# Expert weights in rows of 16 KB a partition, gate and up read with a step of four columns

### What does this kernel compute?

```python
h2 = modulate(rms_norm(x, norm2_g), sh2[:, None], sc2[:, None])      # modulate: h * (1 + scale) + shift, by feature
# router: group and expert logits = h2 @ w_group, h2 @ w_expert; the top two experts of the best group
def run(args):                                                        # block of tokens of one expert
    xblk, e = args
    return (jax.nn.silu(xblk @ w_gate[e]) * (xblk @ w_up[e])) @ w_down[e]
# w_gate, w_up: [32, 1024, 512]; w_down: [32, 512, 1024]
x = x + g2[:, None] * sum over the token's two experts of weight * run(...)
```

### What was edited?

The three weight loads of a block take eight (gate, up) or four (down) consecutive rows of the matrix to a partition, one contiguous run of 16 KB. So feature f lies on partition f // 8 of chunk f mod 8, and hidden unit h on partition h // 4 of part h mod 4. To match, ScalarE writes the normalised tile with its features permuted, the router's weights are loaded in that order, and the scale and shift columns are permuted once in the setup by two small matmuls and four VectorE steps ahead of them. TensorE reads gate and up for strip q of the hidden units as every fourth column from q on, where it read 128 columns in a row. The extra block's loads of gate and up are one run of 16 KB a partition too, and its down weights come as 12 KB and 4 KB.

```diff
         def moe_load(eng, expert, slot, wait_used=None):
...
-                eng.dma_start(dst, A[src][ds(expert, 1)].rearrange("a (k p) c -> p (a k) c", p=P)
+                eng.dma_start(dst.rearrange("p k c -> p (k c)"), expert_rows(src, expert).rearrange("p k c -> p (k c)")
                               ).then_inc(moe_in[slot][n], 16)
...
+        def expert_rows(src, expert):
+
+            return A[src][ds(expert, 1)].rearrange("a (p k) c -> p (a k) c", p=P)
...
-            sp.dma_start(wr[:, :, :], A["w_route"].rearrange("(k p) c -> p k c", p=P)).then_inc(e_weights_in, 16)
+            sp.dma_start(wr.rearrange("p k c -> p (k c)"), A["w_route"].rearrange("(p k) c -> p (k c)", p=P)).then_inc(e_weights_in, 16)
...
+            pe.wait_ge(e_setup.sem, 7)
+            for n, spread in enumerate(spreads):
+                mm = pe.matmul(psum[4][:, KD * n:KD * (n + 1)], spread, places, start=True, stop=True)
+            mm.then_inc(grow_done, 1)
...
+            step(dve.tensor_reduce(eights, ident.rearrange("p (b c) -> p b c", c=8), AX.X, ALU.add))
+            step(dve.tensor_reduce(places, ident.rearrange("p (b c) -> p c b", c=8), AX.X, ALU.add))
+            shape = [P, KD, 16]
+            for spread, v in zip(spreads, (scale2[:, :], modc[:, 24:32, 0])):
+                step(dve.tensor_tensor(spread.rearrange("p (k b) -> p k b", k=KD), v.unsqueeze(2).to_broadcast(shape),
+                                       eights.unsqueeze(1).to_broadcast(shape), ALU.mult))
...
+            dve.wait_ge(grow_done, 5)
+            step(dve.tensor_copy(scale2[:, :], psum[4][:, 0:KD]))
+            step(dve.tensor_copy(modc[:, 24:32, 0], psum[4][:, KD:2 * KD]))
...
-            act.activation(xn2, x1[:, tile.slot], ACT.Copy, scale=estat[:, 3:4]).then_inc(n2_ready.sem, 1)
+
+            act.activation(xn2.rearrange("p (k q) -> p k q", k=KD), x1[:, tile.slot].rearrange("p (q k) -> p k q", k=KD),
+                           ACT.Copy, scale=estat[:, 3:4]).then_inc(n2_ready.sem, 1)
...
                         mm = pe.matmul(bank[r, 0:2 * P], xT[s][:, k, STRIP * c:STRIP * (c + 1)],
-                                       wgu[w][:, :, k, P * q:P * (q + 1)], start=(k == 0), stop=(k == KD - 1),
+                                       wgu[w][:, :, k].rearrange("p n (c q) -> p n q c", q=4)[:, :, q], start=(k == 0), stop=(k == KD - 1),
```

More of the change, by code:

```diff
@@ L1592, in build @@
         e_weights_in = sem("e_weights_in")
-        e_setup = Signal(sem("e_setup"), 0, 4)
+        e_setup = Signal(sem("e_setup"), 0, 10)
+        spreads = [h2T[:, 0], h2T[:, 1]]
+        eights, places = h2T[:, 2, 0:16], h2T[:, 2, 16:24]
         grow_done = sem("grow_done")
@@ L2056, in m_sync_over @@
             expert = sp.value_load(ctl[0:1, ds(k, 1)], min_val=0, max_val=EXPERTS - 1)
-            def rows(src):
-                return A[src][ds(expert, 1)].rearrange("a (k p) c -> p (a k) c", p=P)
             sp.wait_ge(over_up, k + (MOD_FIRST + 1))
-            sp.dma_start(wgu[2][:, 0], rows("w_gate")).then_inc(over_in[0], 16)
-            sp.dma_start(wgu[2][:, 1], rows("w_up")).then_inc(over_in[1], 16)
+            sp.dma_start(wgu[2][:, 0].rearrange("p k c -> p (k c)"), expert_rows("w_gate", expert).rearrange("p k c -> p (k c)")).then_inc(over_in[0], 16)
+            sp.dma_start(wgu[2][:, 1].rearrange("p k c -> p (k c)"), expert_rows("w_up", expert).rearrange("p k c -> p (k c)")).then_inc(over_in[1], 16)
             sp.wait_ge(over_down, k + (MOD_FIRST + 1))
-            sp.dma_start(over_w_down, rows("w_down")[:, 0:HB - 1]).then_inc(over_in[2], 16)
-            sp.dma_start(over_down_last.unsqueeze(1), rows("w_down")[:, HB - 1:HB]).then_inc(over_in[2], 16)
+            sp.dma_start(over_w_down, expert_rows("w_down", expert)[:, 0:HB - 1]).then_inc(over_in[2], 16)
+            sp.dma_start(over_down_last.unsqueeze(1), expert_rows("w_down", expert)[:, HB - 1:HB]).then_inc(over_in[2], 16)
         def m_fetch(pool, tile, over):
```

### Where does the old version spend its time?

One profiled execution on the slowest core, in us unless ns is written; L12 is line 12 of the kernel. 1 busy time (PEld: TensorE's weight loads), 2 busy tenths in 40 slices (PEclk: granted clock), 3 DMA queues, 4 the chain that ended last, 5 costly groups with the idle time before them and its releaser, 6 DMA issues.

```text
span 1874.6 us, 38837 instructions
## 1 busy us (share of the span) xinstructions
PE 1588.8 (85%) x15530; PEld 968.4 (52%) x15530; DVE 684.6 (37%) x1545; ACT 495.8 (26%) x1024; POOL 232.1 (12%) x369
## 2 busy tenths in 40 slices
PE   2899999999398888988886995599999999999940
PEld 1565555555266566666663553355555555555520
DVE  1223332233356656566542335522212122222216
ACT  2121211222256565555540111111111111111101
POOL 0022222222041110111010000000000000000005
PEclk7899999999699999999898997699999999999975
DMA  9411111111944222022128331199999999999858
GB/s 364 150 36 67 66 66 66 66 66 66 341 163 148 88 88 76 14 87 88 46 102 329 145 123 45 58 379 383 386 381 387 380 384 384 381 385 380 300 201 317
DMA packets 153559, 374.17 MB, mean 200 GB/s; under 512 B 7713, under 2 KB 31476, under 8 KB 151188
## 3 DMA queue, kind: packets, MB, share of 16 engines
q1 hardware_dynamic: 127380, 325.93, 47.0%
q10 hardware_dynamic: 20000, 25.57, 3.9%
q0 software_dynamic: 6112, 21.76, 3.6%
HBM read 321.46 MB, written 60.03 MB: 204 GB/s over the span
## 4 chain that ended last, share of the span: by engine, by line
PE 58%; DMA 20%; issue 12%; DVE 4%; ACT 3%; POOL 1%; SPq 1%; ACTq 0%; POOLq 0%; DVEq 0%
PE banks L567 18%; DMA arena<-w_up 17%; PE banks L2114 12%; PE banks L1176 5%; PE banks L1195 5%; PE banks L1138 4%; PE banks L2132 3%; PE banks L1126 2%; PE banks L1153 2%; ACT arena L1323 1%; PE banks L573 1%; DMA arena<-pack 1%; ACT arena L1332 1%; DMA arena<-expert_out,row_at 1%; DMA rowv<-rows 1%
## 5 line engine op out<-in xcount | busy, mean ns | idle before, releaser
L2114 PE MATMUL banks<-arena 128*32 128x256 f32 x6336 | 359.2, 383 | 40.8 <-DMA arena<-w_up 39.0
L567 PE MATMUL banks<-arena 128*128 128x512 f32 (+4 forms) x928 | 341.8, 524 | 5.9 <-DVE arena L552 5.9
L2114 PEld LDWEIGHTS banks<-arena 128*32 128x32 f32 x6336 | 204.6, 111 | 182.0 <-issue 57.0
L567 PEld LDWEIGHTS banks<-arena 128*128 128x128 f32 x928 | 173.9, 193 | 148.6 <-issue 108.1
L1323 ACT ACTIVATE arena<-banks,arena 128x1280 f32<-128x1280 f32 (+2 forms) x128 | 151.3, 1187 | 131.1 <-DVE arena L1395 112.3
L2132 PE MATMUL banks<-arena 128*32 128x256 f32 x3168 | 184.6, 381 | 0.0
L1395 DVE TENSOR_REDUCE arena<-banks 128x1 f32<-128x1280 f32 x96 | 140.0, 1487 | 79.0 <-PE banks L1126 66.4
L1176 PE MATMUL banks<-consts_sb,arena 128*128 128x128 f32 x792 | 127.5, 291 | 34.0 <-DVE arena L1312 11.7
L1332 ACT ACTIVATE arena<-banks 128x512 f32<-128x512 f32 (+1 forms) x220 | 109.7, 523 | 99.0 <-PE banks L1176 97.3
L2132 PEld LDWEIGHTS banks<-arena 128*32 128x32 f32 x3168 | 96.2, 110 | 64.4
L2173 ACT ACTIVATE arena<-banks 128x128 f32<-128x128 f32 x99 | 27.5, 278 | 374.4 <-PE banks L2114 374.2
(11 more groups left out here) (232 smaller groups left out, 1524.4 us busy)
## 6 DMA issues: line engine op xcount, KB each, us to landing
arena<-w_gate SPq DMA_DIRECT2D x31, 2048.0 KB, 20.1
arena<-w_up SPq DMA_DIRECT2D x31, 2048.0 KB, 24.7
arena<-w_down SPq DMA_DIRECT2D x30, 2048.0 KB, 22.7
arena<-w_mod SPq DMA_DIRECT2D x12, 2048.0 KB, 8.6
pack<-arena SPq DMA_DIRECT2D x8, 2432.0 KB, 8.2
expert_out<-arena ACTq DMA_DIRECT2D x132, 96.0 KB, 6.6
arena<-pack SPq DMA_DIRECT2D x8, 1408.0 KB, 10.9
arena<-tokens SPq DMA_DIRECT2D x19, 512.0 KB, 8.6
```

Source lines behind the costliest of these rows:

```text
L567: mm = pe.matmul(Z[zbank(tile, n)][:, 0:w], hT[tile.slot][:, k], w_in_sb[:, k, c:c + w], start=(k == 0), stop=(k == KD - 1))
L2114: mm = pe.matmul(bank[r, 0:2 * P], xT[s][:, k, STRIP * c:STRIP * (c + 1)], wgu[w][:, :, k, P * q:P * (q + 1)], start=(k == 0), stop=(k == ...
```

### What were the times without the change?

| | |
|---|---|
| median of 3 runs | 1888.52 us (1880.27 to 1894.41) |
| profiled execution | 1876.4 us, span 1874.6 us |
| TensorE matmul busy | 1588.8 us, 85% of the span |
| gate and up matmuls (L2114) | 359.2 us busy, of it the chain's 12% |
| down matmuls (L2132) | 184.6 us busy |
| chain: DMA of w_up | 17% of the span |
| HBM read, written | 321.46 MB, 60.03 MB |
| mean granted TensorE clock | 0.931 of 2.4 GHz |

### What was expected?

The prediction took the weight stream to set the blocks' pace, with TensorE's 17.39 us close below. Its sum was 1888.5 - 26 (stream) + 2 (setup), about 1864 us, range 1850 to 1900.

### What happened to the run time?

The edit cost 18.8% of the run time.

The changed kernel takes 2240.24 us (2235.63 to 2242.5, 4 runs) against 1884.72 us before: ratio 1.1876, 95% interval 1.1829 to 1.1923. That is 355.5 us more, slower by 19%, and far over the predicted range.

What follows compares the result with a forecast made beforehand.

Steps and rivals of the forecast that it cites:

- two limits lie close together: Expert blocks: TensorE needs 17.39 us a block, while the weight stream at 385 GB/s sets a pitch of 18.49 us.
- which is then the floor: Expert blocks: longer rows may bring the pitch under TensorE's 17.39 us, which then limits the block.
- The named risk: Gate and up read at 16-byte steps by four column groups: doubled element cost, over 10 us a block; one in five.
- the gain of 24 us: Whole kernel: 1888.5 us less 26 from the weight stream plus 2 for setup, about 1864 us.
- The gain in the stream: Expert blocks: longer rows cut the pitch to about 17.6 us, saving 22 to 26 us over 24 blocks.
- 420 GB/s for gate and up: Weight stream in the expert blocks: at this rate their 4.19 MB take 10.0 us instead of 10.9.
- The setup: Added setup: some six small VectorE steps and two matmuls with handshakes, about 2 us where on the path.

### Why was the prediction wrong?

The forecast was 1864 us, from a gain in the weight stream; the result is 2240.24 us. The main cause: TensorE reads gate and up with one fp32 element out of each 16 bytes, and that doubles the time of those matmuls. With the step alone put on the kernel before, and gate and up still in 2 KB rows, the time was 2238.32 us; with gate and up in 16 KB rows and read in a row again (and down back in 4 KB rows), it was 1861.35 us.

- **What bounds the blocks.** A block is the work for one expert's tokens, 33 in all. The prediction said that two limits lie close together: TensorE with 17.39 us a block and the weight stream with 18.49. That holds. It also means that nothing could absorb an increase on TensorE beyond 1.1 us a block, and the change brought one of 11.5 us.
- **The step that failed.** The sum kept TensorE's 17.39 us as an untouched floor, "which is then the floor", and put the read with a step of 16 bytes aside as a way to a slower kernel with about one chance in five. No row of the kernel before has TensorE reading with a step, so the free read was assumed and not read. The floor rose to 28.90 us: a strip of gate and up (32 tokens) went from 3.6 to 7.4 us, three strips a block, 33 blocks, 379.8 us in all; less the 26.3 us of waiting for the stream that disappeared, an estimate of 353.5 us. In the profiled executions the kernel after took 349.4 us more from the first block on. Another 15.1 us lay ahead of the blocks, 8.3 of them in code that did not change, where the granted clock was 0.91 instead of 0.97 for 200 us.
- **The named risk.** The prediction did name this way to a slower kernel: each element read with the step costs twice, over 10 us for each of 33 blocks, "near 2200 us". The doubling and its size were right (11.5 us a block, 2240 us). What was off is the weight it got, and that it was tied to four column groups reading at once. With a downside over ten times the gain of 24 us, even one chance in five makes the change a poor bet on average. The range to 1900 us left that case out.
- **What the mechanism is.** One account fits all patterns that were run: each 16-byte line that TensorE fetches costs about as much as two fp32 elements, so with two or more elements used of a line the elements set the time, and with one the line does. It is inferred from the times; no trace shows the fetches. Reading in a row (four elements a line) gave strips of 3.59 us. Reading every second column (two elements a line) gave 3.79, reading pairs and skipping six columns (also two a line, but with longer jumps) gave 3.81, reading every fourth gave 7.40 and every eighth 7.50 (one a line in both). The Trainium skill, page "SBUF — State Buffer", section "Specifications (TRN2)", says that SBUF has lines of 16 bytes and that a reader needs at least two hits on each for full bandwidth. These times agree with that rule: the break lies between two and one, though two still cost 6% more than four. The same page, in "Door 1: The DMA port swizzle", gives 4 fp32 as how far one can stride for free; here a step of four doubled the time, and the measurement decides. Whether two elements help as much when they lie on the two sides of a line's border wasn't tried.
- **Not a matter of four column groups.** The prediction blamed the four groups' reading at once. With the step in the output projection instead, whose matmuls use the full array one after the other, and gate and up untouched, sixteen records took 14.56 us instead of 7.03 and the kernel 1987.83 us. Each stream pays by itself.
- **The gain in the stream was real but mis-sized.** I had put the rate at 420 GB/s for gate and up, which was read off the highest 2 us slices of a short stretch and set against the mean of a long one. With gate and up in 16 KB rows and read in a row, the weights' queue moved 396 GB/s instead of 374 in its packets' own time, and the time from block to block, where the stream sets it, fell from 18.49 to 18.03 us, not to 17.6. Still, that kernel took 1861.35 us, ratio 0.9858 (0.982 to 0.9896) to before, within 3 us of the forecast; with half of the gain expected for a block, this nearness is in part luck. From the start of its first block to that of its last it took 588.2 us instead of 603.3 (1198.43 to 1786.63 against 1197.67 to 1800.92 us). So the profiles show 15 us of the gain, and the medians differ by 28 us. Part of the other 13 goes with the mean granted clock of each run: at 0.932 the two kernels took 1859.19 and 1883.92 us, at 0.922 they took 1871.2 and 1889.6, so 18 to 25 us apart. The rest stays open.
- **The setup.** Two microseconds were put down for the added VectorE steps and matmuls. The traces show none on the path: TensorE waits for the router's weights there in any case, 9.83 us with the setup (the changed kernel) and 10.55 without (the kernel before).

### What carries over to other kernels?

Before a layout is changed for the sake of the DMA, look at what the reading engine gets: for TensorE in fp32, two elements out of each 16 bytes cost 6% more than four here, and one costs double. It was the long rows of down that asked for the step, as they regroup the hidden units, which are the output columns of gate and up. The long rows of gate and up regroup only the input features and leave their read in a row: the kernel with just these shows it (1.4% faster). And with a step of two columns even down can come in 8 KB rows: that kernel's blocks followed each other every 17.94 us, against 18.03 with 4 KB rows and no step, and 18.49 before, where the stream limits them. It is no gain over all blocks, as the early ones, which the stream doesn't limit, pay for the step too: 593.0 us from the first start to the last, against 588.2 with no step and 603.3 before. And an assumption that no row of the profile supports deserves its own term in the sum, above all on an engine that is 95% busy.

### What did the runs show of the hardware?

- TensorE, fp32, moving operand (the one that streams through the array; here gate and up): 0.22 us for four 256-column records side by side in a row (3.59 us by 16), 0.24 us with two elements per 16 bytes, 0.46 us with one, at full clock in all.
- ScalarE's copy with the permutation costs about twice as well: a 128 x 1024 tile took 1148 ns before and 2154 ns after, where it reads every eighth element (group by line, durations min, median, max; first before, then after). It cost little in the end, since TensorE is nearly full in that stage. Whether the reading or something else in the new pattern costs it wasn't separated.

```profile
L1761 ACT ACTIVATE arena<-arena x8: 1147/1148/1149, 1021.0 to 1146.2; 128x1024 f32<-128x1024 f32 x8
```

```profile
L1782 ACT ACTIVATE arena<-arena x8: 2132/2154/2162, 1029.3 to 1160.3; 128x1024 f32<-128x1024 f32 x8
```

- VectorE's multiply of 128 x 512 did not slow down: in the kernel with the step in the output projection it read PSUM at a step of 128 elements and took 692 ns, as it did in a row.
